# State-space B loaded as 4 KB rows and turned on TensorE

### Which function is being tuned?

```python
def s5_mixer(u, a_re, a_im, log_dt, b_re, b_im, c_re, c_im, d, w_glu):
    ...
    f_re = (num_re * a_re + num_im * a_im) / den
    f_im = (num_im * a_re - num_re * a_im) / den
    bb_re, bb_im = cmul(f_re[..., None], f_im[..., None], b_re.astype(f32), b_im.astype(f32))
    ...
    def chunk_step(carry, u_c):
        ...
        bu_re = jnp.einsum('tbgh,gph->tbgp', u_c, bb_re)
        bu_im = jnp.einsum('tbgh,gph->tbgp', u_c, bb_im)
        acr, aci, hr, hi = lax.associative_scan(combine, (a_el_re, a_el_im, bu_re, bu_im), axis=0)
        ...
# the S5 layer
mod = c_act @ w_ada[i] + b_ada[i]
h = modulate(rms_norm(x, norm_g[i, 0]), sh1, sc1)
h = s5_mixer(h, ...)
```

### What was edited?

Each of `b_re` and `b_im` is loaded in one DMA on ScalarE's queue, group by group: 32 partitions, two rows of 1024 floats (4 KB) each. TensorE then turns it, one product for each of the 16 inputs `h` of each part (32 in all, 32 x 128 in, 128 x 32 out), into PSUM banks 6 and 7, before its first `w_ada` product. VectorE's complex product reads B from there, with a step of 32 floats between the inputs of a group.

```diff
-        BN = at("b_nat", [P, 2, GI, GH], 116)
+        BR = at("b_rows", [GI, 2, 2, NS * GH], 96)
...
 @block.gpsimd
-            for g2 in range(2):
-                for c, b in enumerate((b_re, b_im)):
-                    pool.dma_start(BN[g2 * NS:(g2 + 1) * NS, c, :, :],
-                                   b[g2 * GI:(g2 + 1) * GI, :, :].rearrange("g p h -> p g h")).then_inc(bn_in, 16)
...
 @block.tensor
             tr(PS[:, 3, 0:96], AROWS[:, :, :].rearrange("a g p -> a (g p)"), IDENT[0:96, 0:96]).then_inc(rows_ps, 1)
+            pe.wait_ge(bn_in, 32)
+            for c in range(2):
+                for h in range(GH):
+                    last = tr(PS[:, 6 + c, h * GI:(h + 1) * GI],
+                              BR[:, c, :, :].rearrange("g x (n h) -> g h (x n)", h=GH)[:, h, :], IDENT[0:GI, 0:GI])
+                last.then_inc(rows_ps, 1)
...
 @block.scalar
             for i, a in enumerate((a_re, a_im)):
                 act.dma_start(AROWS[32 * i:32 * i + 32, :, :], a.rearrange("(x g) p -> g x p", x=2)).then_inc(a_in, 16)
+            for c, b in enumerate((b_re, b_im)):
+                act.dma_start(BR[:, c, :, :], b.rearrange("(x g) n h -> g x (n h)", x=2)).then_inc(bn_in, 16)
...
 @block.vector
-            dve.wait_ge(bn_in, 64)
+            dve.wait_ge(rows_ps, 4)
             fb = [sm(31 + i).unsqueeze(2).broadcast_to([P, GI, GH]) for i in range(2)]
-            cmul([BB[:, c, :, :] for c in range(2)], fb, [BN[:, c, :, :] for c in range(2)], tb).then_inc(bb_ok, 1)
+            bn = [PS[:, 6 + c, :].rearrange("p (h g) -> p g h", h=GH) for c in range(2)]
+            cmul([BB[:, c, :, :] for c in range(2)], fb, bn, tb).then_inc(bb_ok, 1)
```

### What did one profiled run look like?

One profiled execution on the slowest core, in us unless ns is written; L12 is line 12 of the kernel. 1 busy time (PEld: TensorE's weight loads), 2 busy tenths in 40 slices (PEclk: granted clock), 3 DMA queues, 4 the chain that ended last, 5 costly groups with the idle time before them and its releaser, 6 DMA issues.

```text
span 1030.0 us, 16688 instructions
## 1 busy us (share of the span) xinstructions
PE 960.7 (93%) x6332; PEld 802.3 (78%) x6333; DVE 850.4 (83%) x1123; ACT 643.4 (62%) x820; POOL 55.8 (5%) x116
## 2 busy tenths in 40 slices
PE   2696799899999999989999999999999999999995
PEld 0474688899999979767888888888888888888884
DVE  7889975498778866986688998989899898998984
ACT  4665264544443435675677868678686786868762
POOL 4003300010000001001000000000000000000000
PEclk9887799999999999999999999999999999999998
DMA  9967793699979759511489999999999999999961
GB/s 259 391 261 205 158 326 120 243 338 352 310 279 315 274 185 376 205 44 62 134 328 377 332 402 315 385 368 325 395 315 386 356 339 387 327 383 352 351 238 63
DMA packets 134241, 297.64 MB, mean 289 GB/s; under 512 B 9493, under 2 KB 40842, under 8 KB 133914
## 3 DMA queue, kind: packets, MB, share of 16 engines
q1 hardware_dynamic: 126026, 282.92, 76.7%
q0 software_dynamic: 4080, 8.48, 2.9%
q10 hardware_dynamic: 4064, 5.26, 1.8%
HBM read 291.06 MB, written 3.16 MB: 286 GB/s over the span
## 4 chain that ended last, share of the span: by engine, by line
PE 84%; DVE 11%; ACT 3%; issue 1%; DMA 1%; ACTq 0%; SPq 0%; DVEq 0%
PE ps L647 25%; PE ps L649 24%; PE ps L648 24%; PE ps L1192 1%; PE ps L691 1%; PE ps L1034 1%; PE ps L724 1%; PE ps L731 1%; PE ps L1165 1%; PE ps L1166 1%; DVE s_out_map L1995 1%; PE ps L1143 1%; PE ps L738 1%; DMA mod_rows<-ada_wide 0%; DVE s_g L2060 0%
## 5 line engine op out<-in xcount | busy, mean ns | idle before, releaser
L2404 DVE TENSOR_TENSOR w_lo<-raw,w_hi 128x2048 fp32r<-128x2048 f32 x162 | 365.5, 2287 | 33.3 <-ACT w_hi L1664 33.3
L1664 ACT ACTIVATE w_hi<-raw 128x2048 fp32r<-128x2048 f32 x162 | 302.9, 1912 | 0.0
L647 PE MATMUL ps<-w_hi,xe_hi 128*128 128x512 f32 x448 | 177.4, 396 | 1.3 <-DVE xe_lo L2364 1.3
L649 PE MATMUL ps<-w_hi,xe_lo 128*128 128x512 f32 x448 | 175.3, 391 | 0.0
L648 PE MATMUL ps<-w_lo,xe_hi 128*128 128x512 f32 x448 | 174.7, 390 | 0.0
L1763 DVE TENSOR_TENSOR w_lo<-raw,w_hi 128x2048 fp32r<-128x2048 f32 (+3 forms) x59 | 131.4, 2248 | 26.9 <-ACT w_hi L1317 26.9
L1317 ACT ACTIVATE w_hi<-raw 128x2048 fp32r<-128x2048 f32 (+3 forms) x59 | 108.7, 1873 | 10.9 <-DMA raw<-in_mla_w_in 6.3
L647 PE MATMUL ps<-act_hi,w_hi 128*128 128x256 f32 x352 | 100.6, 286 | 1.9 <-DVE act_lo L1961 1.9
L649 PE MATMUL ps<-act_hi,w_lo 128*128 128x256 f32 x352 | 99.6, 283 | 0.0
L648 PE MATMUL ps<-act_lo,w_hi 128*128 128x256 f32 x352 | 99.6, 283 | 0.0
L647 PEld LDWEIGHTS ps<-w_hi,xe_hi 128*128 128x128 f32 x448 | 84.2, 188 | 18.3 <-issue 1.5
(11 more groups left out here) (457 smaller groups left out, 1612.8 us busy)
## 6 DMA issues: line engine op xcount, KB each, us to landing
raw<-in_moe_w_in SPq DMA_DIRECT2D x112, 1024.0 KB, 7.1
raw<-in_moe_w_out SPq DMA_DIRECT2D x56, 1024.0 KB, 8.5
raw<-in_w_ada SPq DMA_DIRECT2D x48, 1024.0 KB, 7.2
raw<-in_ffn_w_in SPq DMA_DIRECT2D x44, 512.0 KB, 6.6
raw<-in_ffn_w_out SPq DMA_DIRECT2D x11, 1024.0 KB, 7.3
raw<-in_ssm_w_glu SPq DMA_DIRECT2D x16, 512.0 KB, 6.5
raw<-in_mla_w_o SPq DMA_DIRECT2D x4, 1024.0 KB, 8.5
raw<-in_mla_w_uq SPq DMA_DIRECT2D x3, 768.0 KB, 7.7
```

The lines of the kernel that those rows point to most:

```text
L647: mm(dst, st[0], mv[0], start=first, stop=False)
L649: return mm(dst, st[1], mv[0], start=False, stop=last)
L1664: af(HI[:, (V_MOE + m) % RING, :], RAW[:, (RAW_OF_W[V_MOE] + m) % RING, :], cp).then_inc(hi_done, 1)
L2404: tt_(LO[:, slot, :], RAW[:, (RAW_OF_W[V_MOE] + m) % RING, :], HI[:, slot, :].bitcast(F32), ALU.subtract)\
```

### How long did it take before?

| | |
|---|---|
| time, median of 3 (lowest to highest) | 1033.37 us (1030.79 to 1036.36) |
| span of the profiled execution | 1030.0 us |
| TensorE busy | 960.7 us (93%) |
| VectorE busy | 850.4 us (83%) |
| ScalarE busy | 643.4 us (62%) |
| GpSimd busy | 55.8 us (5%) |
| moved by DMA | 297.64 MB, mean 289 GB/s |

### Did it help?

About level: a run takes 0.47% more time than it did.

The kernel became slower: 1039.11 us (median of 5, 1037.62 to 1039.69) against 1033.88 us (median of 5, 1030.79 to 1036.36) for the kernel before, timed together. The ratio is 1.0047, with a 95% interval of 1.0029 to 1.0066, or 3 to 7 us. The profiled executions took 1037.0 and 1030.0 us.

What follows compares the result with a forecast made beforehand. VectorE, busy 5.69 of 6 us from 18 to 24 us, was taken to bound the kernel where the change acts. Terms +0.6 + 0.4 - 0.5 = +0.5 us of 1033.4 us; predicted 1033.7 us, range 1029.5 to 1037.5.

Steps and rivals of the forecast that it cites:

- two more issues of 0.45 us each in front of the table load: ScalarE, before the table load at 4.49 us: Exp ends near 6.9 us, so VectorE loses 0.6 us.
- B has slack: VectorE's first product reading B, at 23.43 us: B lands near 15 us, about 8 us of slack, earlier B worth nothing.
- The 32 turns fit TensorE's idle time: TensorE before its first w_ada product: 32 turns take an estimated 7 us, about 8 to 15 us, inside idle time.
- The first w_ada load some 2 us sooner: Transfer engines without GpSimd's four slow loads: load landing at 18.02 us comes some 2 us sooner, TensorE's products too; nothing counted.
- Four products of VectorE that read B from PSUM: VectorE's complex product: four products read PSUM in place of SBUF, 0.1 us more each on 0.69 us, 0.4 us.
- GpSimd out of VectorE's way: VectorE step of 0.70 us beside GpSimd's memsets, its like 0.20 us: with GpSimd earlier, 0.5 us may go.
- The stated way to the slow side: ScalarE's queue: B lands late, TensorE finishes near 30 us, VectorE's chain 6.6 us later, 1040 us; slower by over 0.5%: 0.08.

### Why was the prediction wrong?

The forecast was no change: 1033.7 us, from 1029.5 to 1037.5, with 0.85 for within 0.5% and the slower side at 0.08. Measured: 1039.11 us, ratio 1.0047 (1.0029 to 1.0066), outside the range on the slow side, by a central ratio still just within 0.5%.

**The main cause.** ScalarE's program stood for 6.81 us in the issue of its fourth load of C. With the two new loads of B ahead of C, that issue began with 1629 packets waiting in ScalarE's DMA queue (1233 in the kernel before, where it took 0.53 us). ScalarE's first Exp, with its table load, stands behind the issue and ran at 13.10 us in place of 5.78 us; VectorE's chain waited for it. With that one load issued after the functions, and all else of the change kept, the kernel took 1033.17 us, ratio 0.9998 (0.998 to 1.0016). That this issue cost the time is shown by that run. That the packets waiting made it stand is read from how nine issues of eight kernels are ordered; the exact rule stays open.

**The step that failed: two more issues of 0.45 us each in front of the table load, +0.6 us on the path.** The two issues of B did take 0.45 and 0.52 us. But the cost was taken as their own length, as if an issue's length did not depend on what waits in its queue. The term was +7.05 us (VectorE's use of Exp, 6.31 to 13.36 us), not +0.6 us. The profiled executions end 7.0 us apart (1030.0 and 1037.0 us). The timed runs are 5.2 us apart by the medians and 3 to 7 us by the interval; the five of the kernel before alone spread over 5.6 us, so one profiled pair is no exact measure of the end.

**How little it takes.** The size of B is not needed. In the kernel before, 591 packets had started by 3.93 us, when the fourth load of C was issued. With C issued at 3.20 us in place of 2.17 us, behind the 1 MB load of x that SyncE issues at 2.96 us, only 355 had started by 4.96 us. Two tiny loads (2 KB in all) put ahead of C in the kernel before made it 1039.47 us; the rows with only 64 bytes each made it 1041.54 us (one run), and whole rows 1045.63 us, with GpSimd's loads still there. Nor is the lateness of C needed: in the kernel before with the two loads of whole rows added behind the four of C, C was issued at its old moments, the first load of rows stood for 10.87 us, and the kernel took 1042.58 us. How much of the 6.81 us in the kernel after comes from B's bytes (ScalarE's queue, mostly the rows of B, had 74% of the transfer engines' time from 4.4 to 6 us) and how much from the later C was not separated.

**B has slack, so an earlier B gains nothing: right.** B was turned by 10.51 us and first read at 29.92 us. With the two loads of B issued by SyncE in place of ScalarE, all else of the change kept, the turns ran only from 14.34 us, 3.73 us long, and the kernel took 1032.72 us, ratio 0.9988 (0.9971 to 1.0005).

**The 32 turns fit TensorE's idle time: right, mis-sized.** They took 3.74 us, 0.12 us each, not the 7 us worked out from turns of C of 0.23 us each. Those were no fixed price either: the same 8 turns of C, 1.83 us before, took 1.09 us after, or 0.14 us each.

**The first w_ada load some 2 us sooner, and TensorE's first products with it: the load came sooner, the products did not.** The load landed near 13.4 us in place of 18.0 us, 4.6 us sooner, and the transfers moved 385 GB/s from 10 to 15 us in place of 186. The first product came at 22.99 us in place of 18.02 us, since its other operand, `c_bcast`, is written by VectorE behind the steps that waited for ScalarE's Exp. With the issue of C moved it came at 17.16 us, and again waited for `c_bcast`.

**Four products of VectorE that read B from PSUM, 0.1 us more each, 0.4 us: wrong.** The first of the four took 687 ns with B in PSUM and 691 ns with B in SBUF, the third 681 and 683 ns. The Trainium skill, VectorE: DVE Perf Modes, section "The TRN2 errata — SBUF-src ops pay a fixed extra latency per instruction", gives 120 fixed cycles for a PSUM source and 58 for an SBUF source, at 0.96 GHz an estimated 65 ns more. The durations here do not show it, and no row of the kernel before stood behind the 0.1 us.

**GpSimd out of VectorE's way, -0.5 us: as forecast.** The step that took 0.70 us beside GpSimd's memsets took 0.20 us. A cost of 1.4 us that I had not counted stood against it: TensorE's turn of the parameter rows moved from 4.62 to 6.02 us, as those rows landed later. They landed later behind the bytes of B: in the kernel before with loads of only 64 bytes of each row added, that turn ran at 4.19 us, with whole rows at 6.19 us. With C's issue moved it still ran at 5.91 us, and the first product with B came at 24.07 us, 0.64 us later than before, too little to show in the time.

**The stated way to the slow side** was that B lands late and TensorE finishes turning it near 30 us, for 1040 us. The time came near, by another mechanism: B was early, and its loads held up the engine that issues them.

### What carries over to other kernels?

A DMA issue is not a fixed cost of half a microsecond: it can hold its engine's whole program until part of what waits ahead of it in the queue has been started (here until about 1150 to 1300 packets were left). Count what waits in a queue when a load is added, above all where thousands of small elements stand behind one another, and put loads that are needed late behind the functions that are needed early, or on another queue. When one engine both issues loads and computes on the path, look in the chain of waits for the issue just ahead of its first function.

### What did the runs show of the hardware that was not expected?

- A 4 KB-row load of 64 rows, 80 packets in all, took 10.87 us to issue when 1584 packets waited ahead of it, and 0.45 us for the next one.
- A delay of 1 us in the issue of C cut what the queue had drained at the fourth load from 591 to 280 packets (with the tiny loads). In the kernel before the count stood at 768 by 4.4 us, and at 784 by 6 us; with the tiny loads at 273 and 299. In those 1.6 us SyncE's queue and GpSimd's loads of B had 46% and 51% of the transfer engines' time before, 54% and 39% with the tiny loads, and ScalarE's queue 1% in both. What ScalarE's queue had not started by 4.4 us hardly moved before 6 us.
- Turns of 32 x 128 into 128 x 32 came every 0.12 us, against 0.14 to 0.25 us for the turns of C, 128 x 128: 8 of them took 1.83 us in the kernel before, 1.09 us in the kernel after and 1.97 us with the tiny loads.
- SyncE too stood in its issues, in every run: 5.12 us in one w_ada load of the kernel before, 3.04 to 6.81 us in the others. SyncE computes nothing, so no function stands behind them; what they cost its later loads was not measured.
